# Two-layer mixer trunk on 8 cores: another order of the first weight chunks, norms and products, with early roots on ScalarE

## The diff under test

- ScalarE takes the roots of the first two tiles as Ln and Exp(-0.5 y) instead of GpSimd's power; its table is loaded for Ln first, and a small Silu (WS) loads the other table later.
- Five of the seven turned parts are copied to `xs` by VectorE instead of ScalarE.
- The chunks are issued as c, h, z, u's, pool map, b, zb; c waits for the halo part of x (part 0) instead of part 2, and z for part 3.
- The row of gains comes from ScalarE's queue, and `par` after the second tile's x.
- The second tile's c and h are computed in parts of 128 columns (HC, HH, and the rest in AC, AH), between the first tile's projections; z follows h, and u, zb and b come later. The numbers of unused products (WM) are others.
- In the blocks after the first, the maps of u for the next block stand after c and h instead of around z.

Declarations of semaphores and a tile, and one place with the wait on a turned part, are left out:

```diff
@@ -74,6 +74,11 @@
     return l == 0 and i < 2
 
 
+def root_before(l, i):
+
+    return l == 0 and i < 2
+
+
 def blocks_of(l, i):
 
     return (1, 2, 3, 0) if (l, i) == (DEPTH - 1, NT - 1) else (0, 1, 2, 3)
@@ -135,12 +140,13 @@
         chunks = [oms[n[k]:n[k + 1]] for k in range(places)]
         group(("BU", l, j, i))
         group(("AC", l, j, i))
-        if maps and maps[0] > 0:
+        if maps:
             put(("WP",) + maps + (0,))
         group(("AH", l, j, i))
+        if maps:
+            put(("WP",) + maps + (1,))
         put(("AT", l, j, i))
         if maps and maps[0] > 0:
-            put(("WP",) + maps + (1,))
             if j < NJ - 1:
                 put(("LU", l + 1, j + 1, 0))
             if j == NJ - 2:
@@ -151,11 +157,7 @@
         group(("BZ", l, j, i))
         for s in chunks.pop(0):
             group(s)
-        if maps and maps[0] == 0:
-            put(("WP",) + maps + (0,))
         group(("AZ", l, j, i))
-        if maps and maps[0] == 0:
-            put(("WP",) + maps + (1,))
         put(*[("UH",) + b for b in following.pop(0)])
         group(("BP", l, j, i))
         group(("AB", l, j, i))
@@ -196,40 +198,39 @@
     def first_block():
 
         group(("AC", 0, 0, 0))
-        put(("TR", 0, 0, 1))
+        put(("WM", 0, 8, 0), ("XT", 0, 0, 1), ("TR", 0, 0, 1), ("PQ", 0, 1, 1), ("PR", 0, 1, 1), ("XT", 0, 1, 1))
         group(("AH", 0, 0, 0))
-        put(("TR", 0, 1, 1), ("WP", 0, 0, 0), ("WP", 0, 0, 1), ("AT", 0, 0, 0))
-        group(("BZ", 0, 0, 0))
-        put(("TR", 0, 2, 1))
+        put(("PQ", 0, 2, 1), ("PR", 0, 2, 1), ("HC", 0, 0, 1), ("HH", 0, 0, 1), ("TR", 0, 1, 1), ("XT", 0, 2, 1))
+        put(("WS", 0, 0, 0), ("AT", 0, 0, 0))
+        group(("AZ", 0, 0, 0))
+        put(("HC", 0, 1, 1), ("HH", 0, 1, 1), ("TR", 0, 2, 1), ("WP", 0, 0, 0), ("WP", 0, 0, 1))
+        group(("AC", 0, 0, 1))
+        group(("AH", 0, 0, 1))
+        put(("AT", 0, 0, 1))
+        group(("AZ", 0, 0, 1))
         group(("BU", 0, 0, 0))
         put(*[("UH",) + b for b in following.pop(0)])
-        group(("AC", 0, 0, 1))
-        group(("AH", 0, 0, 1))
+        group(("AB", 0, 0, 0))
+        group(("BZ", 0, 0, 0))
         group(("BP", 0, 0, 0))
-        put(("AT", 0, 0, 1))
         group(("BU", 0, 0, 1))
+        put(*[("UH",) + b for b in following.pop(0)])
+        group(("AB", 0, 0, 1))
+        put(("WP", 0, 1, 0), ("WP", 0, 1, 1))
         group(("BZ", 0, 0, 1))
-        group(("AZ", 0, 0, 0))
-        put(*[("UH",) + b for b in following.pop(0)])
         group(("BP", 0, 0, 1))
-        group(("AZ", 0, 0, 1))
-        put(("WP", 0, 1, 0), ("WP", 0, 1, 1))
-        group(("AB", 0, 0, 0))
-        group(("AB", 0, 0, 1))
 
     put(("LX", 0, 0, 0), ("LX", 0, 0, 1), ("UH",) + blocks[0])
-    put(("GB", 0, 0, 0), ("WM", 0, 24, 0))
+    put(("GB", 0, 0, 0), ("WM", 0, 20, 0))
     early(1, 0)
     early(0, 0)
-    put(("LQ", 0, Q_C, 0), ("LQ", 0, Q_H, 0))
+    put(("LQ", 0, Q_C, 0), ("LQ", 0, Q_H, 0), ("LQ", 0, Q_Z, 0), ("LU", 0, 0, 0), ("LP", 0, 0, 0), ("LQ", 0, Q_B, 0),
+        ("LQ", 0, Q_ZB, 0))
+    put(("TR", 0, 1, 0), ("WM", 0, 8, 0))
     early(2, 0)
+    put(("TR", 0, 0, 0), ("WM", 0, 14, 0))
     early(3, 0)
-    put(("TR", 0, 1, 0), ("WM", 0, 10, 0), ("TR", 0, 0, 0), ("WM", 0, 16, 0), ("LU", 0, 0, 0), ("LP", 0, 0, 0))
-    early(0, 1)
-    put(("TR", 0, 2, 0), ("WM", 0, 12, 0), ("TR", 0, 3, 0), ("WM", 0, 24, 0), ("LQ", 0, Q_ZB, 0))
-    early(1, 1)
-    put(("LQ", 0, Q_Z, 0), ("LQ", 0, Q_B, 0))
-    early(2, 1)
+    put(("TR", 0, 2, 0), ("WM", 0, 8, 0), ("TR", 0, 3, 0), ("PQ", 0, 0, 1), ("PR", 0, 0, 1), ("WM", 0, 4, 0))
     put(("LU", 0, 1, 0), ("LP", 0, 1, 0), ("LW", 0, 1, 0))
     due.append([7, ("LU", 0, 2, 0)])
     due.append([8, ("LW", 0, 2, 0)])
@@ -303,7 +304,9 @@
     nSilu = count("AZ", "BZ")
     nPQ = count("PQ")
     nXT = count("XT")
-    nTR = count("TR")
+    turned_by_dve = [("TR", 0, 1, 0), ("TR", 0, 0, 0), ("TR", 0, len(PARTS[0]) - 1, 0), ("TR", 0, 0, 1), ("TR", 0, 2, 1)]
+    nTR = {s: n + 1 for n, s in enumerate(s for s in plan if s[0] == "TR" and s not in turned_by_dve)}
+    nPR = {s: n + 1 for n, s in enumerate(s for s in plan if s[0] == "PR" and not root_before(s[1], s[3]))}
     nWP = count("WP")
     nLU = count("LU")
     nOM, total = {}, 0
@@ -330,6 +333,8 @@
     opening = {}
     for s in projected:
         opening.setdefault((s[1], s[3]), s)
+    split = (projected[0],)
+    pieced = {("AC", 0, 0, 1): "HC", ("AH", 0, 0, 1): "HH"}
     nG = {s: n + 1 for n, s in enumerate(groups)}
     NB = 8
     NPRE, NPOST = len(nPQ), len(nOR)
@@ -531,6 +541,10 @@
 
             return (d_wut, 16 * (j + 1)) if l > 0 else (d_wut0[j], 16)
 
+        def copied_by(s):
+
+            return (xs_copied_dve, turned_by_dve.index(s) + 1) if s in turned_by_dve else (xs_copied, nTR[s])
+
         def wait_drained(e, s):
 
             kind, l, b, i = s
@@ -560,13 +574,11 @@
                     if kind == "LX":
                         if i == 2:
                             e.wait_ge(d_wa[1], 16)
-                        if i == 0:
-                            e.dma_start(out=grow_of, in_=gains[0, 0, 0:1, :]).then_inc(d_grow, 16)
                         for p in ((1, 0, 2, 3) if i == 0 else range(len(PARTS[i]))):
                             slot = PARTS[i][p][2]
                             at = 0 if slot is None else HALO + SUB * slot
                             e.dma_start(out=x_of(p, i), in_=x_in[at:at + PARTS[i][p][1], :]).then_inc(d_x[i][p], 16)
-                        if i == 0:
+                        if i == 1:
                             e.dma_start(out=par_sb[:], in_=par[:, :]).then_inc(d_par, 16)
                     elif kind == "LG" and p == 0:
                         e.wait_ge(xt_done, max(nXT[t] for t in turned if t[1] == l - 1))
@@ -619,30 +631,45 @@
                 def wait_part(l, p, i):
 
                     if by_pe(l, i):
-                        e.wait_ge(xs_copied, nTR[("TR", l, p, i)])
+                        e.wait_ge(*copied_by(("TR", l, p, i)))
                     else:
                         e.wait_ge(*turn_of(("XT", l, p, i)))
 
                 def project(s, q):
                     l, j, i = s[1:]
-                    if s == opening[(l, i)]:
-                        for p in range(len(PARTS[i]) - (s == projected[0])):
+                    if s in pieced:
+                        wait_part(l, len(PARTS[i]) - 1, i)
+                    elif s == opening[(l, i)]:
+                        for p in range(len(PARTS[i]) - (s in split)):
                             wait_part(l, p, i)
                     weights(l, j, q)
                     b = free_bank(s)
                     w = WIDTHS[i]
                     f = first_in(l, j, i) if q == Q_U else {Q_C: first_conv, Q_H: first_conv}.get(q, first_out)(l, i)
-                    if s == projected[0]:
+                    if s in split:
                         last = PARTS[i][-1][0]
                         for k in range(KC):
                             e.matmul(b[:, f:last], lhsT=win_sb[j][:, q, k, :], rhs=xs_of(l, i)[:, k, f:last],
                                      start=(k == 0), stop=(k == KC - 1))
                         wait_part(l, len(PARTS[i]) - 1, i)
                         f = last
+                    elif s in pieced:
+                        f = PARTS[i][-1][0]
                     for k in range(KC):
                         mm = e.matmul(b[:, f:w], lhsT=win_sb[j][:, q, k, :], rhs=xs_of(l, i)[:, k, f:w],
                                       start=(k == 0), stop=(k == KC - 1))
                     mm.then_inc(group_done, 1)
+
+                def piece(s, q, p):
+
+                    l, j, i = s[1:]
+                    wait_part(l, p, i)
+                    weights(l, j, q)
+                    b = free_bank(s)
+                    at, rows, _ = PARTS[i][p]
+                    for k in range(KC):
+                        e.matmul(b[:, at:at + rows], lhsT=win_sb[j][:, q, k, :], rhs=xs_of(l, i)[:, k, at:at + rows],
+                                 start=(k == 0), stop=(k == KC - 1))
 
                 e.wait_ge(ones_set, 1)
                 e.wait_ge(ident_set, 1)
@@ -676,6 +703,10 @@
                             mm = e.matmul(bank[0:rows, 0:QUART], lhsT=y_of(l, i)[:, k, at:at + rows],
                                           rhs=wout_sb[:, 1, k, cols], start=(k == 0), stop=(k == KC - 1))
                         mm.then_inc(group_done, 1)
+                    elif kind == "HC":
+                        piece(("AC", l, 0, i), Q_C, b)
+                    elif kind == "HH":
+                        piece(("AH", l, 0, i), Q_H, b)
                     elif kind == "AC":
                         project(s, Q_C)
                     elif kind == "AH":
@@ -741,8 +772,9 @@
 
             @block.scalar
             def _(e):
+                e.dma_start(out=grow_of, in_=gains[0, 0, 0:1, :]).then_inc(d_grow, 16)
                 e.wait_ge(ones_set, 1)
```

(42 more changed lines are left out.)

## What the kernel has to compute

```python
def reference(x, pre_norm, w_in, conv_w, conv_b, w_pool, pool_scale, w_out, post_norm):
    A = CONV_WIDTH_CH          # 512
    P = POOL_WIDTH_CH          # 512
    for l in range(DEPTH):     # 2
        hn = rmsnorm(x, pre_norm[l])
        proj = jnp.einsum('bsd,dc->bsc', hn, w_in[l])
        b_a = proj[..., 0:A]
        c_a = proj[..., A:2 * A]
        h_a = proj[..., 2 * A:3 * A]
        z_a = proj[..., 3 * A:4 * A]
        u_b = proj[..., 4 * A:4 * A + P]
        z_b = proj[..., 4 * A + P:4 * A + 2 * P]
        y_a = b_a * causal_depthwise_conv3(c_a * h_a, conv_w[l], conv_b[l])
        y_a = y_a * jax.nn.silu(z_a)
        y_b = multiscale_pool(u_b, w_pool[l], pool_scale[l]) * jax.nn.silu(z_b)
        y = jnp.concatenate([y_a, y_b], axis=-1)
        out = jnp.einsum('bsc,cd->bsd', y, w_out[l])
        x = x + rmsnorm(out, post_norm[l])
    return x
```

## Where the time went without the edit

| | before |
|---|---|
| median of 3 runs | 479.21 us (478.82 to 479.51) |
| profiled execution | 478.87 us |
| its span on the slowest core | 477.3 us |
| cores, fastest to slowest span | 476.2 to 477.3 us |
| TensorE (PE) busy | 466.9 us, 98% |
| VectorE (DVE), ScalarE (ACT), GpSimd (POOL) busy | 332.3, 202.2, 193.5 us |
| granted TensorE clock, mean of a core | 0.996 to 0.999 |

### One profiled run, no edit

One profiled execution on the slowest core, in us unless ns is written; L12 is line 12 of the kernel. 1 busy time (PEld: TensorE's weight loads), 2 busy tenths in 40 slices (PEclk: granted clock), 3 DMA queues, 4 the chain that ended last, 5 costly groups with the idle time before them and its releaser, 6 DMA issues.

```text
span 477.3 us, 9731 instructions; the slowest of 8 cores (476.2 to 477.3 us)
## 1 busy us (share of the span) xinstructions
PE 466.9 (98%) x2690; PEld 256.6 (54%) x2690; DVE 332.3 (70%) x495; ACT 202.2 (42%) x438; POOL 193.5 (41%) x358
## 2 busy tenths in 40 slices
PE   7999999999999999999999999999999999999995
PEld 4855555555554444555555565555555444455552
DVE  3465677869776776777677778768677567666766
ACT  5653444444434442654344434334443433333335
POOL 3734333564624452453244335425543343232120
PEclk9999999999999999999999999999999999999999
DMA  7899996391100004133979377212321022101114
GB/s 214 160 155 215 213 171 105 101 266 33 24 2 22 23 2 88 30 67 60 155 128 145 68 130 131 69 49 67 89 69 45 22 66 68 46 0 46 44 45 177
DMA packets 37927, 43.09 MB, mean 90 GB/s; under 512 B 29137, under 2 KB 29265, under 8 KB 37362
## 3 DMA queue, kind: packets, MB, share of 16 engines
q0 software_dynamic: 4752, 17.04, 22.7%
q1 hardware_dynamic: 33122, 25.43, 19.2%
HBM read 44.23 MB, written 8.39 MB: 110 GB/s over the span
## 4 chain that ended last, share of the span: by engine, by line
PE 94%; DMA 1%; issue 1%; ACT 1%; POOL 1%; DVE 1%; DVEq 0%; SPq 0%; ACTq 0%; POOLq 0%
PE bank L643 69%; PE bank L737 23%; DMA xh_sb<-x_in 1%; PE bank L659 1%; PE bank L697 1%; PE bank L670 1%; DVE xt L867 0%; ACT sz L803 0%; POOL pre L1034 0%; ACT squares L758 0%; POOL pre L1037 0%; PE bank L716 0%; POOL win L1008 0%; PE bank L638 0%; ACT xs L763 0%
## 5 line engine op out<-in xcount | busy, mean ns | idle before, releaser
L643 PE MATMUL bank<-xs,win 128*128 128x384 bf16 (+5 forms) x1920 | 345.1, 337 | 1.0 <-ACT xs L763 0.7
L643 PEld LDWEIGHTS bank<-xs,win 128*128 128x128 bf16 x1920 | 186.6, 98 | 149.7 <-issue 2.1
L737 PE MATMUL bank<-wout,y 128*128 128x512 bf16 x504 | 117.6, 379 | 0.0
L1092 POOL TENSOR_TENSOR y<-c,sz 128x384 bf16<-128x384 f32 (+2 forms) x40 | 43.8, 1094 | 153.2 <-DVE c L898 135.5
L737 PEld LDWEIGHTS bank<-wout,y 128*128 128x128 bf16 x504 | 49.3, 98 | 55.0
L966 DVE TENSOR_TENSOR og<-bank,gpost 128x512 f32<-128x512 f32 x63 | 43.1, 688 | 50.1 <-ACT squares L820 49.3
L781 ACT ACTIVATE c<-ch,par_sb 128x384 f32<-128x384 f32 (+2 forms) x40 | 29.2, 730 | 110.7 <-DVE ch L880 110.6
L820 ACT ACTIVATE squares<-bank 128x512 bf16<-128x512 f32 x63 | 37.5, 595 | 81.8 <-PE bank L737 81.5
L891 DVE SCALAR_TENSOR_TENSOR c<-ch,par_sb,c 128x384 f32<-128x384 f32 (+2 forms) x80 | 51.5, 644 | 21.0 <-ACT c L781 16.8
L867 DVE SCALAR_TENSOR_TENSOR xt<-x_sb,pre,gpre 128x1024 bf16<-128x1024 f32 x32 | 41.0, 1282 | 10.4 <-POOL pre L1037 6.8
L803 ACT ACTIVATE sz<-bank 128x384 f32<-128x384 f32 (+2 forms) x80 | 39.5, 503 | 14.2 <-PE bank L643 14.1
(11 more groups left out here) (66 smaller groups left out, 235.2 us busy)
## 6 DMA issues: line engine op xcount, KB each, us to landing
x_sb<-x_in SPq DMA_DIRECT2D x16, 512.0 KB, 9.1
o<-x_sb SPq DMA_DIRECT2D x15, 512.0 KB, 2.6
win<-w_in POOLq DMA_DIRECT2D x7, 768.0 KB, 13.7
wout<-w_out POOLq DMA_DIRECT2D x4, 1024.0 KB, 23.3
win<-w_in POOLq DMA_DIRECT2D x7, 512.0 KB, 9.3
win<-w_in POOLq DMA_DIRECT2D x5, 256.0 KB, 6.5
og<-w_u POOLq DMA_DIRECT2D x4, 256.0 KB, 9.1
gpost<-gains SPq DMA_DIRECT2D x2, 512.0 KB, 12.6
```

The source lines that it names most:

```text
L643: mm = e.matmul(b[:, f:w], lhsT=win_sb[j][:, q, k, :], rhs=xs_of(l, i)[:, k, f:w], start=(k == 0), stop=(k == KC - 1))
L737: mm = e.matmul(bank[0:rows, :], lhsT=y_of(l, i)[:, k, at:at + rows], rhs=wout_sb[:, h, k, :], start=(k == order[0]), stop=(k == order[-1]))
L1092: e.tensor_tensor(out=y_of(l, i)[:, b, fo:w], in0=c_sb[n % 2][:, fo:w], in1=sz_sb[z % 3][:, fo:w], op=ALU.mult).then_inc(ya_done, 1)
```

## Measured

The kernel now needs 0.59% more time.

The changed kernel took 482.66 us (median of 8 runs, 480.36 to 541.59) against 479.15 us for the kernel before in the same comparison. Three of its eight runs, at 507 to 542 us, had cores at 0.87 to 0.94 of the clock and are left out of every ratio, and in the comparison that the first four experiments share cores 4 to 7 ran at 0.97 to 0.98 of the clock in every kernel, the one before among them, so that only the spans of cores 0 to 3 are read from it. The ratio is 1.0059, with a 95% interval of 1.0042 to 1.0076: it is slower. The five runs that count in it have a median of 481.67 us.

The account below looks back on a forecast made before the run. TensorE was taken to bound the kernel, so only its unused time before about 28 us could be won: 2.7 - 1.1 - 0.4 - 0.5 + 0.4, about 1.1 us, taken as 1.5; 477.7 us, range 476.0 to 479.8 us.

Parts of the forecast that it names:

- The start: Opening: TensorE's first projection starts at 16.9 instead of 19.56 us, 2.7 us earlier, as weights leave 3 us earlier.
- The clock at the start: Around the first projection: about 2.2 us of new early work runs at half pace, taking 1.1 us back.
- The step that failed: Second tile's c and h by parts: the last part may wait about 0.5 us for its copy by VectorE.
- the gaps that were to close by 0.4 us: TensorE's gaps of 0.64 us between 19.3 and 27.7 us partly close, winning 0.4 us.
- The rival: Opening: ScalarE in series feeds the second tile late, three TensorE stalls of a microsecond, later clock; 480.8 us; slower 0.14.

Follow-up runs that it names:

- the first four experiments: Changed kernel with the copy ahead of the taps (488.38 us), table load behind the taps' first step (487.81 us), 44 unused products in the gap (491.1 us), unaltered (490.39 us).

## Afterwards

### Why the prediction was wrong

It forecast 477.7 us, faster; the measured time is 482.66 us against 479.15 us, and by the ratio of 1.0059 the change is slower.

**The main cause.** The change puts a copy on which TensorE depends, that of the second tile's last turned part, into VectorE's order behind two taps of the convolution. The taps wait for ScalarE, which at that moment loads the table of Silu for 1.28 us, a load that was not there before because the roots had not been on ScalarE (a core of the kernel before shows two loads in all, one of the changed kernel three). TensorE stands still, waiting 2.33 us for the copy, on every core; and three of the eight cores in one profiled execution, five in another, then run at half clock for some 3 us, which costs each of them another 1.6 us. With one stage moved so that the copy comes ahead of the taps, the wait was 0.7 us, no core of two profiled executions lost the clock there, and the kernel took 478.74 us against 479.01 us for the one before (ratio 0.9992, 0.9982 to 1.0003). That single move takes away the whole of the measured loss. With the table load moved behind the taps' first step instead, and the copy left behind the taps, the wait was 0.8 us. With the wait left and 44 unused products in its place, no core of 16 lost the clock and the kernel took 480.48 us.

**The start.** The forecast was 2.7 us earlier, from a c chunk issued 3 us earlier. It came at 16.0 instead of 18.4 us on the mean of the cores, 2.4 us earlier. This step held.

**The clock at the start.** The forecast took 1.1 us back because the new early work, 2.2 us of it, was expected at half pace until 18.9 us (from a start at 16.9 us it would be 2.0 us and 1.0 us back). This did not happen: the eight products of the first projection took 1.09 us on each of the eight cores, and on the slowest core the 14 fillers (unused products) at 11.27 us already took 0.95 us together, 68 ns each. The 107 ns that the forecast built on were those of 12 fillers on the slowest core before; on six of its eight cores these 12 took 0.83 us, 69 ns each. The term should have been near nothing. The profile's granted clock does not tell this pace: on that slowest core it reads 1.00 in every stretch from 6 to 20 us. A slow start does occur: in another execution of the changed kernel one core did its first projection in 1.98 us, at half clock.

**The step that failed.** The term of 0.5 us for the second tile's last part, which "may wait about 0.5 us for its copy by VectorE". It leaves out what stands ahead of the copy in VectorE's order, the taps, and what these in turn wait for, ScalarE behind its table load. The wait measured 2.33 us. With it the gaps that were to close by 0.4 us grew instead: from 19.3 to 27.7 us TensorE was busy 6.32 of 8.40 us on the slowest core, where it had been busy 7.76 us. The Trainium skill, in "PSUM — Partial Sum Buffer", section "Engine vs sequencer instructions", says that the queues of ScalarE, VectorE and GpSimd are strictly first in, first out; the trace agrees: the copy's input was ready at 25.44 us, VectorE was idle until 25.88 us and did the taps first, and the copy began at 27.17 us. On the table load, the Trainium skill, in "ScalarE: Activation LUTs", section "What ACT_TABLE_LOAD costs", gives about 1.28 us for the load and a drain of 1.38 us beside it. The trace shows the 1.28 us, but no such drain: ScalarE's last copy ended at 23.58 us, the load began at 23.60 us, and ScalarE's next step at 24.89 us.

**What was not in the sum.** The clock may fall behind a wait in the middle of the opening. The prediction reckoned with the clock only around the first projection. The number that shows it: the span less the moment at which TensorE comes back from the wait is 448.8 to 449.0 us on cores that keep the clock and 450.3 to 450.6 us on those that lose it, and with unused products in the gap it was 448.8 us even on a core that restarted as late as 29.27 us.

**The rival.** The way to the other side that was named, ScalarE with squares, roots and a table load in series feeding the second tile late, then a stall and a later clock, at 480.8 us, has much of what happened. ScalarE's series does set the pace of the second tile: the turning of its second part comes 5.65 us after the first projection, released by a scaling for which VectorE had waited 0.99 us for ScalarE's root. But it was one stall of 2.33 us, not three of a microsecond; it came from VectorE's order; and the clock did not rise later, it fell again. This way shared a chance of 0.14 for slower, and its 480.8 us lay outside the range of 476.0 to 479.8 us. The chain was in the diff: the small Silu stands directly ahead of the taps' first step, and the taps directly ahead of the copy.

**Why the mended order wins so little.** With the copy ahead of the taps a mean core gains 1.0 us (475.7 against 476.7 us). In a profiled execution of it the first projection starts at 16.3 us on the mean, 2.1 us earlier than before, but TensorE's work becomes dense at 26.7 us, only 0.3 us earlier than the 27.0 us of before; from there on it needs 0.8 us less. By the rows it is ScalarE's squares and roots that hold what lies between, though no run moved them: the turning of the second tile's second part comes 5.66 us after the first projection on seven of the eight cores, and the restart 10.4 us after it. Waits for the h chunk of 0.3 to 0.4 us do not change this; only one of 0.90 us, on the eighth core, made it 5.86 and 10.6 us. The slowest core, which sets the time, gained 0.5 us on the mean. Of the split only the stall and the clock were isolated by runs; what the roots on ScalarE, the parts and the order of the chunks bring or cost each was not tried.

### What to carry to other kernels

When an operation moves to another engine, write down what stands ahead of it in that engine's order and what each of those waits for; its own inputs say only when it could run. A table load of 1.28 us is hidden only where no one waits for ScalarE, so place it behind the step that others need next. In a kernel that TensorE bounds, a wait in the middle of the opening can cost more than its own length, since the clock may fall behind it on some cores, and on many cores the slowest one sets the time.

### What the hardware showed beyond that

- A wait of TensorE of 2.3 us was followed by 1.2 GHz on 3 of 8 cores in one profiled execution and on 5 of 8 in another, with the same program and the same length of the wait; with the wait at 0.8 us or less, on none of 24 cores in three executions, and with the gap filled on none of 16. A wait of 1.86 us for the c chunk was followed by it on one core, one of 1.78 us on a core of another execution was not. In the kernel before, two of eight cores lost it in the opening behind waits of 1.0 us (granted clock 0.64 and 0.51 on core 1 from 12 to 16 us, 0.50 and 0.65 on core 5 from 16 to 20 us). So the length of one wait alone does not decide it.
- Chunks issued earlier were longer under way: on the slowest core of each, in the first 24 us, the median from issue to landing of the five single chunks went from 6.5 to 11.6 us. The h chunk was issued 3.7 us earlier, and TensorE still waited for it until 19.2 us, 11.57 us after the issue. That wait of 0.72 us did not move the restart, which came 12.0 us after the first projection on the cores without it too.
